# Four of five row tiles projected during the attention over the cached pages, instead of ahead of it

## What was changed

- Tile 4 is combined, normalised and projected first, with all its six blocks; the four other tiles are only normalised and transposed (XTP, columns by rows) ahead of the attention.
- Their projections are cut into 48 pieces of 128 rows by 256 columns. Twelve of them run inside each of the rounds 0 to 3, beside one sample. Their weights come again from memory, 256 columns at a time into two buffers (WB), and ScalarE multiplies them by the norm's gains, which before were applied to the rows. Each piece goes from its PSUM bank over two small buffers to memory.
- The prompt's heads all run in rounds 4 to 7, four heads (20 units) per round instead of two, beside one sample. Two tables of ticks take the place of one.
- The rounds are written out; the loops with a register over rounds 1 to 6 are gone.
- The sample's cached keys and values are loaded from further ahead of round 0.

The core of the diff (removed lines of rewritten functions are left out):

```diff
+ORDER = [(4, 0, 1, 2, 3), (0, 1, 2, 3, 4)]
+NORMS += [("proj", _t) for _t in ORDER[0]] + [("r1", _t) for _t in range(NT)]
...
+class ProjectTicks:
+    PJ = [3 * u + 1 for u in range(UNITS)]
+    N1 = [3 * u + 2 for u in range(8)]
+    N2 = [3 * u + 3 for u in range(8)]
+    TR = [3 * u + 6 for u in range(8)]
+    VC = [3 * u + 4 for u in range(8, UNITS)]
+    GAIN = (8, 21, 33)
+    NEXT = (14, 26, 37)
+    N = 39
+    QK = (0, 2, 16, 18)
+    HI = (6, 10)
+    OB, OT = 13, 14
+    SCORE = (19, 20)
+    MAX, EXP = 21, 22
+    PT = (25, 26, 27, 28, 29)
+    NEW = 32
+    LO = (32, 35)
+    K1 = (1, 3, 4, 6, 7, 9, 10, 12)
+    K0 = (14, 15, 17, 23, 24, 27, 30, 31)
...
+class PromptTicks:
+    S = [3 * u + 1 for u in range(STEPS)]
+    T = [3 * u + 4 for u in range(STEPS)]
+    V = [3 * u + 5 for u in range(STEPS)]
+    N = 3 * STEPS + 3
+    QK = (0, 4, 27, 31)
+    HI = (10, 17)
+    OB, OT = 21, 23
+    SCORE = (32, 34)
+    MAX, EXP = 36, 38
+    PT = (42, 44, 46, 48, 50)
+    NEW = 53
+    LO = (53, 59)
+    K1 = (1, 4, 7, 9, 12, 15, 18, 20)
+    K0 = (24, 25, 28, 40, 43, 46, 49, 52)
...
+def unit(n):
+    return n // UNITS, n % UNITS // 4, n % 4
...
+        WB = [W[:, 2, 2 * D * j:2 * D * j + 2 * D].rearrange("p (k n) -> p k n", k=KC) for j in range(2)]
+        QST = [W[:, 2, 2 * D * j:2 * D * j + TP] for j in range(2)]
+        KST = [W[:, 2, 2 * D * j + TP:2 * D * j + 2 * TP] for j in range(2)]
+        VST = W[:, 2, 2 * TP:2 * TP + NT * P].rearrange("p (t n) -> p t n", n=P)
+        XTP = W[:, 3, :].rearrange("p (k n) -> p k n", k=KC)
...
             sp.wait_ge(sem("small_in"), 16 * SMALL)
+            for ch in (1, 2, 3, 0):
+                sp.wait_ge(sem("h_sum"), ch + 1 if ch else NT)
+                load_keys(0, 0, ch)
+            sp.wait_ge(sem("t4_mm"), 2)
+            for j in range(2):
+                sp.dma_start(WB[j], (wkvf, wq)[j][:, :, 0:GW]).then_inc(sem(f"wb_in{j}"), 16)
+            sp.wait_ge(sem("t4_mm"), 3)
             for ch in range(2):
...
-            attention_loads(0, first=True)
-            with sp.Fori(1, NB - 1) as i:
+            for i in range(NB):
                 attention_loads(i)
-            attention_loads(NB - 1, last=True)
...
+            def stage(n):
+                i, hh = n // 2, n % 2
+                if n < 2:
+                    pool.wait_ge(sem("pj_mm"), LAST + 1 - 4 * (1 - hh))
+                else:
+                    pool.wait_ge(sem("pu_v"), 5 * (n - 1))
+                settled(pool)
                 for dst, src in ((QST, QTD), (KST, KTD)):
...
+            def project4(x, banks, slots):
                 for b, s in zip(banks, slots):
+                    w = W[:, s, :].rearrange("p (k n) -> p k n", k=KC)
+                    for k in (0, 4, 1, 5, 2, 6, 3, 7):
+                        up = 64 * (k // 4)
+                        mm = pe.matmul(PS[up:up + 64, b, :], x[:, k, :], w[:, k, :], start=(k % 4 == 0),
+                                       stop=(k % 4 == 3), tile_position=(0, up), skip_group_check=True)
+                mm.then_inc(sem("t4_mm"), 1)
...
+            def rows_tr(n):
+                pe.wait_ge(sem("pun_ready"), n + 1)
+                after(pe, sem("xrow_ready"), n - 1)
+                transposes(UN[n % 2], 0, P, KC).then_inc(sem("pun_tr"), 1)
+            pe.wait_ge(sem("pun_ready"), 1)
+            narrow(UN[0], 0, KC).then_inc(sem("pun_tr"), 1)
...
+            pe.wait_ge(sem("proj_in_q"), 32)
+            pe.wait_ge(sem("ux_ready"), 2)
+            project4(UQ4, (6, 7), QSLOT)
+            pe.wait_ge(sem("proj_in_k"), 32)
+            project4(UK4, (2, 3), KSLOT)
+            pe.wait_ge(sem("proj_in_v"), 32)
+            project4(UK4, (4, 5), VSLOT)
+            pe.wait_ge(sem("f_ready"), 1)
+            rows_tr(1)
+            pe.wait_ge(sem("qn_ready"), 1)
+            narrow(QN, 6, 1).then_inc(sem("t4_tr"), 1)
+            rows_tr(2)
+            pe.wait_ge(sem("kn_ready"), 2)
+            narrow(KN, 2, 1).then_inc(sem("t4_tr"), 1)
+            rows_tr(3)
+            rows_tr(4)
...
+            def project(n):
+                g, w, t = unit(n)
+                j, b = n // 4, (4, 6, 7)[n % 3]
                 if t == 0:
+                    pe.wait_ge(sem("wb_ready"), j + 1)
+                after(pe, sem("pj_free"), n - 2)
+                if n in (1, 2):
+                    pe.wait_ge(sem("ct_ready"), n)
                 for k in range(KC):
+                    mm = pe.matmul(PS[:, b, 0:GW], XTP[:, k, t * P:t * P + P], WB[j % 2][:, k, :], start=(k == 0), stop=(k == KC - 1))
+                mm.then_inc(sem("pj_mm"), 1)
+            def columns(n):
+                b = (4, 6, 7)[n % 3]
+                pe.wait_ge(sem("pj_normed"), normed(n))
+                for x in range(2):
+                    mm = pe.transpose(PS[:, b, GW + P * x:GW + P * x + P], NR[n % 2][:, P * x:P * x + P], ident)
+                mm.then_inc(sem("pj_tr"), 1)
...
+                T = ticks(i)
+                for n in range(T.N):
+                    if n in T.QK:
+                        qk(T.QK.index(n))
+                    if i and n in T.HI:
+                        values(i - 1, 2 + T.HI.index(n))
+                    if i and n == T.OT:
                         out_transposes(i - 1)
+                    if n in T.PT:
+                        p_transposes(T.PT.index(n))
+                    if n in T.LO:
+                        values(i, T.LO.index(n))
+                    if n == T.NEW and i < NB - 1:
                         new_keys(i + 1)
+                    if i < PHASE:
+                        if n in T.TR:
+                            columns(UNITS * i + T.TR.index(n))
+                        if n in T.PJ:
+                            project(UNITS * i + T.PJ.index(n))
+                        if i == 0 and n == T.PJ[0]:
+                            cumulated()
+                    else:
+                        if n - 1 in T.S and T.S.index(n - 1) % 5 == 4:
+                            s_tail(T.S.index(n - 1))
+                        if n in T.V:
+                            v_step(T.V.index(n))
+                        if n in T.T:
+                            t_step(T.T.index(n))
+                        if n in T.S:
+                            s_step(T.S.index(n))
             new_keys(0)
-            attention(0, first=True, shift=SHIFT)
-            with pe.Fori(1, NB - 1) as i:
+            for i in range(NB):
                 attention(i)
-            attention(NB - 1, last=True)
             def project_out(t):
...
+            def gain(j):
+                g, w = j // 3, j % 3
+                act.wait_ge(sem(f"wb_in{j % 2}"), 16 * (j // 2 + 1))
+                for k in range(KC):
+                    ins = act.activation(WB[j % 2][:, k, :], WB[j % 2][:, k, :], ACT.Copy, scale=gains[:, 3 if w == 1 else 2, k:k + 1])
+                ins.then_inc(sem("wb_ready"), 1)
...
+            def squares(n):
+                b = (4, 6, 7)[n % 3]
+                act.wait_ge(sem("pj_mm"), n + 1)
+                act.activation(SQG, PS[:, b, 0:GW], ACT.Square).then_inc(sem("head_step"), 1)
+                act.wait_ge(sem("head_step"), 3 * normed(n) + 5)
+                act.activation(hsd[:, n % 2, 0:4], hms[:, n % 2, 0:4], ACT.Sqrt).then_inc(sem("head_step"), 1)
+            def columns_out(n):
+                g, w, t = unit(n)
+                b = (4, 6, 7)[n % 3]
+                if w == 0:
+                    act.wait_ge(sem("pj_normed"), normed(n))
+                    act.dma_start(kp_out[t * P:t * P + P, GW * g:GW * g + GW], NR[n % 2]).then_inc(sem(f"row_out{n % 2}"), 16)
+                act.wait_ge(sem("pj_tr"), normed(n))
+                after(act, sem(f"col_out{n % 2}"), 32 * columns_stored(n - 2))
+                act.activation(TS[n % 2], PS[:, b, GW:2 * GW], ACT.Copy, scale=qg[:, 0:1] if w else 1.0).then_inc(sem("pj_free"), 1)
+                act.wait_ge(sem("pj_free"), n + 1)
+                dst = QTD if w else KTD
                 for hh in range(2):
+                    act.dma_start(dst[HEADS * g + hh:HEADS * g + HEADS:2, 0:DH, t * P:t * P + P].rearrange("h d t -> d h t"),
+                                  TS[n % 2][DH * hh:DH * hh + DH, :].rearrange("p (h t) -> p h t", t=P)).then_inc(sem(f"col_out{n % 2}"), 16)
+            def values_out(n):
+                g, w, t = unit(n)
+                b = (4, 6, 7)[n % 3]
+                act.wait_ge(sem("pj_mm"), n + 1)
+                act.wait_ge(sem("pj_tr"), normed(n - 2))
+                after(act, sem(f"row_out{n % 2}"), 16 * rows_stored(n - 2))
+                act.activation(NR[n % 2], PS[:, b, 0:GW], ACT.Copy).then_inc(sem("pj_free"), 1)
+                act.wait_ge(sem("pj_free"), n + 1)
+                act.dma_start(vp_out[t * P:t * P + P, GW * g:GW * g + GW], NR[n % 2]).then_inc(sem(f"row_out{n % 2}"), 16)
+            def weights_next(j):
+                g, w = j // 3, j % 3
+                act.wait_ge(sem("pj_mm"), 4 * (j - 1))
```

(120 more changed lines are left out.)

742 lines of the change are left out of this document (304 added, 438 removed).

## What the kernel has to compute

```python
k_p, v_p, logf_p = shared_kv(hp, kv_norm_g, w_kvf, b_f, k_norm_g)
k_s, v_s, logf_s = shared_kv(hs, kv_norm_g, w_kvf, b_f, k_norm_g)
c_p = jnp.cumsum(logf_p, axis=1)
k_past = cache_k[page_table].reshape(n_s, past_len, N_HEADS, HEAD_DIM)
v_past = cache_v[page_table].reshape(n_s, past_len, N_HEADS, HEAD_DIM)
...
qp = project_queries(hp, attn_norm_g[j], w_q[j], q_norm_g[j])
qs = project_queries(hs, attn_norm_g[j], w_q[j], q_norm_g[j])
op = forget_attn_prompt(qp, k_p, v_p, c_p)
os_ = forget_attn_sample(qs, k_s, v_s, c_s, k_past, v_past, c_past)
hp = hp + op.reshape(hp.shape) @ w_o[j]
hs = hs + os_.reshape(hs.shape) @ w_o[j]
```

## Where the time went without the edit

| | us |
|---|---|
| median of 3 runs | 1577.88 |
| lowest, highest | 1573.23, 1583.01 |
| profiled execution, its own time | 1576.44 |
| span in its profile | 1574.5 |
| PE (TensorE) busy | 1333.4 (85%) |
| DVE (VectorE) busy | 498.2 (32%) |
| ACT (ScalarE) busy | 288.8 (18%) |

### Profiler output for the unedited kernel

One profiled execution on the slowest core, in us unless ns is written; L12 is line 12 of the kernel. 1 busy time (PEld: TensorE's weight loads), 2 busy tenths in 40 slices (PEclk: granted clock), 3 DMA queues, 4 the chain that ended last, 5 costly groups with the idle time before them and its releaser, 6 DMA issues.

```text
span 1574.5 us, 37168 instructions
## 1 busy us (share of the span) xinstructions
PE 1333.4 (85%) x15552; PEld 963.6 (61%) x15552; DVE 498.2 (32%) x983; ACT 288.8 (18%) x672; POOL 119.1 (8%) x176
## 2 busy tenths in 40 slices
PE   4989999999579999647798888779699599999991
PEld 3878888888435454324454445445445589888880
DVE  2331001000042231655666666675213310000103
ACT  2121001001011111313333323332211000101010
POOL 1003000000110000010101010100000210000002
PEclk9789999999889999858888798889798699999996
DMA  8349999999960131486898998999353189999975
GB/s 225 144 153 314 380 383 383 384 387 374 322 216 27 54 107 54 134 290 226 305 316 324 341 340 307 351 373 341 136 216 140 46 284 380 388 391 389 389 276 197
DMA packets 139936, 424.72 MB, mean 270 GB/s; under 512 B 28583, under 2 KB 42984, under 8 KB 130895
## 3 DMA queue, kind: packets, MB, share of 16 engines
q1 hardware_dynamic: 108375, 367.64, 63.1%
q0 software_dynamic: 10448, 29.73, 6.3%
q10 hardware_dynamic: 21040, 26.29, 4.8%
HBM read 393.73 MB, written 30.24 MB: 269 GB/s over the span
## 4 chain that ended last, share of the span: by engine, by line
PE 54%; DMA 20%; issue 13%; DVE 5%; SPq 3%; ACT 3%; POOL 1%; ACTq 1%; DVEq 0%; POOLq 0%
DMA W<-in_w_up 16%; PE PS L995 11%; PE PS L882 5%; PE PS L1182 4%; PE PS L878 4%; PE PS L913 4%; PE PS L908 4%; PE PS L1124 3%; PE PS L1164 2%; PE PS L817 2%; PE PS L1094 2%; PE PS L1145 1%; PE PS L1199 1%; DVE W L2055 1%; SPq L407 1%
## 5 line engine op out<-in xcount | busy, mean ns | idle before, releaser
L878 PE MATMUL PS<-W,KV 128*32 128x384 f32 x3072 | 343.6, 489 | 18.4 <-DMA W<-in_w_up 13.9
L882 PE MATMUL PS<-W,KV 128*32 128x128 f32 x3072 | 346.6, 274 | 0.0
L882 PEld LDWEIGHTS PS<-W,KV 128*32 128x32 f32 x3072 | 334.4, 110 | 1.5
L908 PE MATMUL PS<-W,KV 128*32 128x384 f32 x1536 | 174.8, 492 | 5.5 <-ACT KV L1345 5.5
L913 PE MATMUL PS<-W,KV 128*32 128x128 f32 (+1 forms) x1024 | 174.7, 329 | 0.0
L1784 DVE TENSOR_TENSOR KV<-KV,PS 128x384 f32<-128x384 f32 x32 | 17.7, 554 | 495.3 <-PE PS L894 477.9
L995 PE MATMUL PS<-W,KV 128*128 128x512 f32 x384 | 169.2, 598 | 1.5 <-DVE KV L1634 1.5
L1956 DVE STREAM_TRANSPOSE KV<-KV 128x1024 f32<-128x1024 f32 x128 | 156.5, 1232 | 13.0 <-DMA KV<-in_cache_k 12.7
L878 PEld LDWEIGHTS PS<-W,KV 128*32 128x32 f32 x3072 | 141.7, 110 | 25.3 <-DMA W<-in_w_up 19.8
L995 PEld LDWEIGHTS PS<-W,KV 128*128 128x128 f32 x384 | 72.7, 192 | 88.7 <-issue 88.7
L913 PEld LDWEIGHTS PS<-W,KV 128*32 128x32 f32 x1024 | 102.4, 110 | 16.1 <-issue 0.2
(11 more groups left out here) (249 smaller groups left out, 1427.2 us busy)
## 6 DMA issues: line engine op xcount, KB each, us to landing
W<-in_w_gate SPq DMA_DIRECT2D x32, 2048.0 KB, 15.5
W<-in_w_up SPq DMA_DIRECT2D x32, 2048.0 KB, 22.4
W<-in_w_down SPq DMA_DIRECT2D x32, 2048.0 KB, 11.6
KV<-in_cache_k SPq DMA_DIRECT2D x256, 256.0 KB, 5.5
W<-in_cache_v SPq DMA_DIRECT2D x128, 512.0 KB, 6.6
yd<-KV ACTq DMA_DIRECT2D x32, 288.0 KB, 7.2
W<-in_w_kvf SPq DMA_DIRECT2D x4, 2048.0 KB, 15.6
W<-in_w_q SPq DMA_DIRECT2D x2, 2048.0 KB, 16.9
```

What stands on the lines that cost most here:

```text
L878: pe.matmul(PS[32 * q:32 * q + 32, bank, 0:WIDE], x, w[:, k, 0:WIDE], start=(k == 0), stop=(k == KC - 1), tile_position=(0, 32 * q), skip_ ...
L882: mm = pe.matmul(PS[CAP:P, bank, P * q:P * q + P], x, w[:, k, WIDE:FF], start=(k == 0 and q == 0), stop=(k == KC - 1), tile_position=(0, C ...
L908: pe.matmul(PS[32 * q:32 * q + 32, 5 + n, 0:WIDE], h, w[:, f, n * WIDE:n * WIDE + WIDE], start=(f == 0), stop=(f == FC - 1), tile_position ...
```

## On the chip

Slower: a run takes 4.9% more time than it did.

The changed kernel takes 1653.66 us (median of ten runs, 1650.84 to 1655.82) against 1577.56 us of the kernel before (ten runs): a ratio of 1.049, 95% interval 1.0465 to 1.0516. It is slower by 76 us.

A forecast was written before the change was run, and what follows sets the result against it. Each engine's fixed order, TensorE's most, was taken to bound the kernel. Prelude 58, rounds 0 to 3 268, turn 5 and rounds 4 to 7 336 gave 667 against 675 us; with perhaps 5 from the clock, 1565 us, range 1528 to 1604.

The forecast's parts named there:

- the stretch before the change: Kernel before, first projection to last round: about 675 us, with eight rounds taking some 422 us.
- prelude to the first round: Ahead of round 0: tile 4 alone on TensorE, VectorE's tile work and half a sample's key transposes; 58 us.
- rounds 0 to 3, with the projections: Twelve pieces take 42 us beside about 45 us of TensorE work; 67 us each, 268 in all.
- turn and rounds 4 to 7, with four heads each: Turn between the phases 5 us, then four rounds of 84 us, 336 in all.
- the stretch after: Changed kernel, prelude through last round: 667 us, some 8 us less than before.
- 21 us for a head, 84 for a round: Rounds 4 to 7: a head falls from 22.6 us because the sample's work is spread over twice the units.
- The clock: First rounds: evener TensorE load should keep its clock above 0.91, worth perhaps 5 us more.
- The strongest way to a slower kernel: Four-head rounds: heads stay at 23 us, paced by the VectorE and ScalarE chain; adds 32 us, to about 1598 us.
- Prelude and turn: Ahead of round 0, 58 us; between the two phases of rounds, 5 us.
- The base: Stretch before the change, about 675 us, with every one of eight rounds taken at 52.8 us.
- what runs at 697.2 us: Kernel before: taken to be the prompt's first score step, ending the gap after the projections.
- the gap in which TensorE was said to do little: Kernel before, from the last full tile's projection (628.7 us) to the prompt's score step (697.2); the change removes it.

The follow-up runs named there:

- The order of the chain: Changed kernel with the prompt's score step on TensorE and its maximum on VectorE one tick earlier in rounds 4 to 7, ScalarE's order kept: 1635.26 us, ratio 1.0343.

## Looking back

### Why the prediction was wrong

The prediction was a small gain, 1565 us within 1528 to 1604; the kernel takes 1654. The sum was built term by term, so each term can be held against the trace. The stretch is the one from the first projection of the kernel before (444.7 us) to the output projection; the changed kernel is counted from the same 444.7 us, though its own first projection, of tile 4, already begins at 437.5.

| term | forecast, us | measured, us |
|---|---|---|
| the stretch before the change | 675 | 694 (444.7 to 1138.4) |
| prelude to the first round | 58 | 63 (444.7 to 507.9) |
| rounds 0 to 3, with the projections | 268 | 301 (507.9 to 809.2) |
| turn and rounds 4 to 7, with four heads each | 341 | 401 (809.2 to 1210.2) |
| the stretch after | 667 | 765 |

**The step that failed most: "21 us for a head, 84 for a round".** Before, a head took 22.6 us. After, it took 24.7 us and a round 98.9. The prediction held that the sample's work between the steps of a head was what made a head long, so that half as much of it would make heads shorter. It was the other way round. The steps of a head follow one another through the engines with one buffer for the probabilities, and the sample's matmuls filled TensorE's waits in that chain. With half as much to fill them, TensorE waited for the division on VectorE for 17 us per round of four heads (before, 1.2 us per round of two), was granted a mean of 0.76 of its clock in these rounds (0.88 to 0.89 before), and the chain's own steps stretched: the same score step took 1.92 us at 1.2 GHz and 1.02 us at 2.4 GHz within one round.

**The main cause of the slower kernel is this: the prompt's chain was left without enough TensorE work beside it, and the clock fell.** Two runs show it from both sides. With 13 us of matmuls per round whose result nobody reads, put into the waits, the clock of these rounds was 0.92, a round took 89 to 91 us, and the kernel 1618 us, 35 us less. With three quarters of the sample's matmuls left out of these rounds, the clock was 0.55, a round took 104 to 109 us, and the kernel 1680 us in one run, 26 us more. So holding the clock up, at or a little above where it was before, gave back 35 of the 76 us; ahead of the output projection alone it gave back 38 of 72 (that projection began at 1172.0 us instead of 1210.2).

The Trainium skill, "TensorE: Matmul & The Clock Gate", section "What's actually happening", puts it as "the default state is throttled, and activity releases the throttle". The trace agrees as to the direction: with fewer matmuls in these rounds 0.55; as changed, 0.76; with more of them, 0.92. Here the fall came without long pauses: no wait of TensorE in three of these rounds was longer than 2.3 us.

**The rest of that term is the chain itself.** The term for rounds 4 to 7 was 60 us short. The clock explains 38 of them. The other 22 are there with the clock held up: a head then took 22.4 us, not 21, about what it took before. So even at the former clock half as much of the sample's work did not make heads shorter; how long they would be at that clock without the added matmuls was not measured.

**The clock was named in the prediction, but only as a gain.** It expected the clock to rise in the first four rounds, worth 5 us, and it did rise, to 0.93 to 0.95. That the same split takes dense work away from the other four rounds, and with it their clock, was left out of the sum. The strongest way to a slower kernel that it named, heads staying at 23 us because the chain through VectorE and ScalarE sets their pace, describes the 22.4 us with the clock held up; it lacked the clock, which made them 24.7. VectorE's load is not what sets the pace: with the key transposes taken off VectorE (46 to 29 us of work per round) the rounds stayed at 95 to 99 us.

**Rounds 0 to 3: 75 us on the mean and not 67.** TensorE's work was well sized: 67 us busy. What was missed is its wait of 6.2 us per round for the exponential of the sample's scores. It stands behind the row maximum on VectorE, and behind ScalarE's multiplication of the next weights by the gains (3.3 us); with that multiplication moved earlier the wait fell to 3.9 us and the kernel by 5 us. The sum also held no term for the transfers. With seven eighths of the projections' matmuls left out, a round still took about 65 us with the DMA engines 95% busy, since each of these rounds loads a sample's cache and a quarter of the projections' weights, which are loaded twice now; that the transfers were the limit there is read from that trace and not tested by itself. So the projections went where both TensorE and the transfers were near their limit, while in rounds 4 to 7 the DMA share is only 0.56.

**Prelude and turn** were off by a few us only. The base was off by 19 us, and that hid part of the miss: the stretch before was 694 us long and not 675, since the first rounds lasted 58, 57 and 55 us instead of the 52.8 taken for all, and the tail up to the output projection was left out; with 694 the same sum would have forecast a gain of 27 us and not 8. One reading was wrong without changing the sum: what runs at 697.2 us is the second score step of the prompt. The first runs at 685.9, the sample's scores from 679.2, and the gap in which TensorE was said to do little holds 36 us of its work in 68 us, much of it tile 4's projection.

**The account as a whole**, from the first score step of a sample on. Before, eight samples and sixteen heads took 459 us (679.2 to 1138.4). After, sixteen heads with four samples take 401: taking four samples out of these rounds shortened them by only 58 us, 15 each. In front, the four samples with the projections take 364 us where the projections and what follows them took 234: 130 us more, 32 for each sample. The difference, 72 us, is the loss. But that a sample was cheap beside the prompt's chain is in the main the clock again: with the clock held up by added matmuls the sixteen heads with four samples take 363 us, 96 us less than before, or 24 us for a sample. What is left, 34 us, is the difference between 96 and 130.

What stays open: 41 us are left of the loss of 76 when the clock is held up, 34 of them ahead of the output projection and so in front, where a sample beside the projections costs more than beside the heads. The order of the chain and of ScalarE gave back 18 and 5 us in runs of their own; whether these add up with the 35 was not tried, and how the 34 us divide among TensorE's work, the wait for the exponential and the transfers is argued from the traces, not shown by a run.

### What to carry to other kernels

Work that fills the waits of a chain on TensorE is cheap where it stands and may be dear elsewhere: before moving it, ask what remains beside the chain, and count the chain at the clock that the thinner rounds will be granted. Here the rounds with the projections came near two limits, TensorE's work and the transfers, while TensorE waited in the others. A split that evens out TensorE work and bytes per round may do better; none was tried. Forecast the rounds that lose work as carefully as those that gain it.

### What the runs showed of the hardware

- Taking three quarters of a sample's matmuls out of rounds 4 to 7 made the kernel slower by 26 us, and adding matmuls whose result nobody reads made it faster by 35 us; the granted clock of these rounds was 0.55 in the one and 0.92 in the other, against 0.76.
- The clock fell to its lower level in rounds in which TensorE was busy for 82 of 99 us and never waited longer than 2.3 us at a time, but some 40 times in three rounds. The kernel before had a clock of 0.88 in a round of 53 us with TensorE busy for 44, with one wait of up to 5.8 us in it. The busy share does not tell the two apart: at half the clock the same score step is busy for 1.92 us instead of 1.02.
- On an engine that runs in order, moving one step ahead can move another behind a wait: with ScalarE's exponential ahead of the copy for the unit before, a round took 110 to 113 us instead of 99 with the same work.
